# Reciprocal square roots as one power on GpSimd, and sigmoids as tanh, in a two-layer hybrid decoder trunk on eight cores

## The chip, the cores and the metric

One Trainium2 chip, all 8 cores. The same program runs on each core with one sequence of the batch; the cores exchange nothing. The time is the device time of the slowest core in microseconds (us), the median over the runs. Engines: TensorE (PE in the profile), VectorE (DVE), ScalarE (ACT), GpSimd (POOL) and SyncE (SP).

## The reference

The input x is (8, 2048, 1024) in float32; two layers follow one another, each with two sub-layers. `rmsnorm(x, g) = x * rsqrt(mean(x*x) + EPS) * g` with EPS = 1e-6.

```python
for l in range(2):
    h = rmsnorm(x, norm_mix_pre[l]); proj = h @ w_in[l]     # split into q k v g_ret sc_b sc_c sc_x cf_a cf_b gate_logits
    o = head_groupnorm(retention_chunkwise(rotary(q), rotary(k) / 8, v))   # 4 heads, chunks of 128 positions
    y_ret = (silu(g_ret) * o) @ w_ret_out[l]
    y_sc = (sc_b * causal_dwconv(sc_c * sc_x, 3 taps)) @ w_sc_out[l]
    c = causal_dwconv(cf_a * sigmoid(cf_b), 31 taps) + cf_conv_b[l]
    y_cf = silu(layernorm(c, cf_ln_g[l], cf_ln_b[l])) @ w_cf_out[l]
    gates = sigmoid(gate_logits)                            # three gates of 1024 channels
    merged = gates[0] * y_ret + gates[1] * y_sc + gates[2] * y_cf
    x = x + rmsnorm(merged @ w_o[l], norm_mix_post[l])
    h = rmsnorm(x, norm_ffn_pre[l])
    gate, val = split(causal_dwconv(h @ w_up[l], 3 taps))
    x = x + rmsnorm((silu(gate) * val) @ w_down[l], norm_ffn_post[l])
```

Every rmsnorm, the layernorm and the per-head norm need a reciprocal square root; the conformer branch and the three gates need a sigmoid.

## The kernel before, in words

The residual X stays in SBUF. Each layer works on two halves of 1024 positions for the mixing sub-layer (loop `hf`) and on four quarters of 512 positions for the FFN (loop `qt`). There is no scheduler that reorders: every engine executes its instructions in the order in which the Python code writes them, and the class `Sched` (lines 27 to 146) puts a semaphore wait ahead of an instruction for each datum that another engine (or ACT, DVE and POOL themselves) must have finished. `AR.pop` (line 268) puts a barrier over all engines, so stages of a half do not overlap.

A half of the mixing sub-layer runs through these stages, and all four halves (two layers, two halves) look alike:

1. `prenorm` (line 434): squares and sums of 8 token tiles on ACT, a mean, the reciprocal root of a [128, 8] tile, a scaling on DVE, transposes on PE.
2. q and k with rotary position (lines 494 to 519).
3. Retention (lines 535 to 626): 8 chunks of 128 positions. `ret_front(i)` computes v and g (16 matmuls), Silu of g, the scores, the outputs of 4 heads, the state update, the heads' mean and variance (`bn_stats`, `bn_aggr`), adds EPS (line 605), takes the reciprocal root of a [128, 4] tile (line 606), multiplies mean and root (line 607), and normalises the heads with four ACT instructions (line 610). `ret_tail` transposes the result. A chunk asks for 7 banks of PSUM (`pf()`, six banks in rotation, line 341), so the next chunk's score and output banks are those that this chunk's normalisation still reads.
4. The short convolution (lines 631 to 676).
5. The conformer branch: `cf_a * sigmoid(cf_b)` (lines 701, 702), diagonal 31-tap weights built by DVE (`dg31_build`, line 704), the convolution on PE, and a layernorm over channels in two steps of 512 positions (loop of line 729). There the variance is one row, [1, 512], on a single partition; `POW` (line 740) gives its reciprocal root, line 741 multiplies, two float32 matmuls spread both rows over 128 partitions, and Silu on ACT ends it (line 751).
6. The gates (lines 764 to 790): for 8 column blocks, 2 position blocks and 3 branches, 12 matmuls, a sigmoid on ACT and a product on DVE.
7. The output projection with `postnorm` (lines 797 to 808): 8 token tiles, 16 matmuls each; squares on ACT, a reciprocal root of a [128, 1] tile, then four 128x512 instructions of DVE.

An FFN quarter has `prenorm` on 4 tiles, 22 column blocks of up projection, convolution and Silu, and the down projection with `postnorm` on 4 tiles (44 matmuls each).

`POW` (line 408) is the helper of all reciprocal roots: a Sqrt on ACT and then a reciprocal on DVE. Its 108 uses on small tiles are 32 in the retention, 64 in `postnorm` and 12 in `prenorm`; 8 more are on [1, 512] rows. ACT holds one function table at a time; an ACT_TABLE_LOAD stands ahead of an instruction whose function is not in it (52 of them carry line 410, that of Sqrt, and 57 carry line 384, that of the helper `ACT`).

GpSimd does nothing but issue the weight DMAs (`issue_block`, line 351, and `wd_maybe`, line 864), each of which waits until its ring slot has been read.

Of the kernel before, what the change touches and what calls it, by code (L numbers as in the profile page):

```python
# [6 lines left out]
F32 = mybir.dt.float32  # L7
BF16 = mybir.dt.bfloat16
AF = mybir.ActivationFunctionType
ALU = mybir.AluOpType  # L10

D = 1024
# [3 lines left out]
EPS = 1e-6  # L16
# [276 lines left out]
def build(n_layers=NL, dbg=()):  # L293
    nc = bass.Bass("TRN2", target_bir_lowering=False)
# [10 lines left out]
    S = Sched(nc)  # L305
# [7 lines left out]
    IDB = nc.alloc_sbuf_tensor("IDB", [128, 128], BF16)  # L313
    ONEC = nc.alloc_sbuf_tensor("ONEC", [128, 2], BF16)
    ONER = nc.alloc_sbuf_tensor("ONER", [1, 128], F32)
    RS = nc.alloc_sbuf_tensor("RS", [128, 2, 128], F32)
    RB = nc.alloc_sbuf_tensor("RB", [128, 2, 128], BF16)
    PH = nc.alloc_sbuf_tensor("PH", [128, 4, 2], BF16)
# [2 lines left out]
    SM_ = nc.alloc_sbuf_tensor("SMALL", [128, 64], F32)  # L321
# [4 lines left out]
    ident_f = CST[:, C_ID:C_ID + 128]  # L326
# [56 lines left out]
    def ACT(out, in_, func, r, w, **kw):  # L383
        S.op("act", lambda e: e.activation(out=out, in_=in_, func=func, **kw), r, w)  # L384

    def TT(out, in0, in1, op, r, w):
        S.op("dve", lambda e: e.tensor_tensor(out=out, in0=in0, in1=in1, op=op), r, w)  # L387

    def TS(out, in0, s1, s2, op0, op1, r, w):
        if op1 is None:  # L390
            S.op("dve", lambda e: e.tensor_scalar(out=out, in0=in0, scalar1=s1, scalar2=None, op0=op0), r, w)  # L391
        else:
            S.op("dve", lambda e: e.tensor_scalar(out=out, in0=in0, scalar1=s1, scalar2=s2, op0=op0, op1=op1), r, w)

    def STT(out, in0, sc, in1, op0, op1, r, w):
        S.op("dve", lambda e: e.scalar_tensor_tensor(out=out, in0=in0, scalar=sc, in1=in1, op0=op0, op1=op1), r, w)  # L396
# [9 lines left out]
        S.pe([(lambda e, o=o, a=a: e.transpose(out=o, in_=a, identity=IDB[:])) for (o, a) in specs], r, w)  # L406

    def POW(out, in0, r, w):
        tag = w[0] + "~sq"
        S.op("act", lambda e: e.activation(out=out, in_=in0, func=AF.Sqrt), r, [tag])  # L410
        S.op("dve", lambda e: e.reciprocal(out=out, in_=out), [tag], w)  # L411

    def MEMSET(ap, val, w):
        S.op("dve", lambda e: e.memset(ap, val), [], w)
# [10 lines left out]
    for q4 in range(4):  # L425
        S.dma("sp", lambda e, q4=q4: e.dma_start(
            out=X[:, q4 * 4:(q4 + 1) * 4, :],
            in_=x_d[q4 * 512:(q4 + 1) * 512, :].rearrange("(a p) d -> p a d", p=128)),
            "x%d" % q4, writes=["x%d" % (q4 * 4 + a) for a in range(4)])
    CP(IDB[:], ident_f, ["cst"], ["idb"])  # L430
    MEMSET(ONEC[:], 1.0 / 512.0, ["onec"])
    MEMSET(ONER[:], 1.0, ["oner"])

    def prenorm(l, tiles, gcol, HTv, hn_alloc, hn_res):
        nt = len(tiles)
# [19 lines left out]
                else:  # L455
                    TS(dst, p, PV[:, gcol + kc:gcol + kc + 1], None, ALU.mult, None, [pr, "pv"], res)

    def postnorm(tt, Y, Yr, tmpR):
        junk = tmpR["junk"]
        for h in range(2):  # L460
            ACT(junk, Y[h], AF.Square, [Yr[h]], ["junk", "ss2_%d" % h], accum_out=SM_[:, 32 + h:33 + h])
        TT(SM_[:, 34:35], SM_[:, 32:33], SM_[:, 33:34], ALU.add, ["ss2_0", "ss2_1"], ["ms2"])
        TS(SM_[:, 35:36], SM_[:, 34:35], 1.0 / D, EPS, ALU.mult, ALU.add, ["ms2"], ["ms2b"])
        POW(SM_[:, 36:37], SM_[:, 35:36], ["ms2b"], ["rstd2"])
        for h in range(2):
            t, tr = tmpR["t"].get()
            STT(t, Y[h], SM_[:, 36:37], GBC[:, h * 512:(h + 1) * 512], ALU.mult, ALU.mult, [Yr[h], "rstd2", "gbc"], [tr])
            TT(X[:, tt, h * 512:(h + 1) * 512], X[:, tt, h * 512:(h + 1) * 512], t, ALU.add, ["x%d" % tt, tr], ["x%d" % tt])

    for l in range(n_layers):  # L470
        S.dma("sp", lambda e, l=l: e.dma_start(out=PV[:], in_=pv_d[l]), "pv", writes=["pv"])
        for hf in range(2):
# [21 lines left out]
            for which in ("q", "k"):  # L494
                W, wr = wblock(l, which)
                dstT = QT if which == "q" else KT
                for pt in range(2):
                    rp, rr = ropeR.get()
                    S.dma("sp", lambda e, rp=rp, src_=rope_d[:, :, T0 + pt * 512:T0 + (pt + 1) * 512].rearrange("t p n -> p t n"): e.dma_start(
                        out=rp, in_=src_),  # L500
# [180 lines left out]
            G = AR.alloc([4, 1054], BF16)  # L681
# [4 lines left out]
            for j in range(4):  # L686
                W, wr = wblock(l, "cf%d" % j)
                if hf == 0:
                    MEMSET(G[:, j, 0:30], 0.0, ["g%dh" % j])
                else:  # L690
                    CP(G[:, j, 0:30], GH[:, j, :], ["gh%d" % j], ["g%dh" % j])
                for pt in range(2):
                    htr = ["ht%d_%d" % (kc, pt) for kc in range(8)]
                    p2 = []
                    for b in range(2):
                        p, pr = pf()
                        MM([(p, W[:, kc, b * 128:(b + 1) * 128], HT[:, kc, pt * 512:(pt + 1) * 512], kc == 0, kc == 7)
                            for kc in range(8)], htr + [wr], [pr])
                        p2.append((p, pr))
                    sb, sbr = sbR.get()  # L700
                    ACT(sb, p2[1][0], AF.Sigmoid, [p2[1][1]], [sbr])
                    TT(G[:, j, 30 + pt * 512:30 + (pt + 1) * 512], p2[0][0], sb, ALU.mult, [p2[0][1], sbr], ["g%d_%d" % (j, pt)])
                CP(GH[:, j, :], G[:, j, 1024:1054], ["g%d_1" % j, "g%dh" % j], ["gh%d" % j])
            def dg31_build(j):
                dg, dgr = DG31R.get()
                for k in range(31):
                    sc_ap = PV[:, PV_CFW + j * 31 + k:PV_CFW + j * 31 + k + 1]
                    TS(dg[:, k, :], ident_f, sc_ap, None, ALU.mult, None, ["cst", "pv"], [dgr + "_%d" % k])
                return dg, dgr

            dgc = dg31_build(0)
            for j in range(4):
                dgn = dg31_build(j + 1) if j + 1 < 4 else None
                dg, dgr = dgc
# [14 lines left out]
            for pt in range(2):  # L729
# [16 lines left out]
                for j in range(4):  # L746
# [5 lines left out]
                        scale=PV[:, PV_LNG + j:PV_LNG + j + 1], bias=PV[:, PV_LNB + j:PV_LNB + j + 1])  # L752
# [11 lines left out]
            for f in range(8):  # L764
                Wgb, wgr_ = wblock(l, "gb%d" % f)
                wbr_ = wgr_
                Wg_ = Wgb[:, 0, 0:3072].rearrange("p (k n) -> p k n", n=384)
                Wb_ = Wgb[:, 0, 3072:4608].rearrange("p (k n) -> p k n", n=384)
                for pt in range(2):
                    sl = slice(pt * 512, (pt + 1) * 512)  # L770
                    htr = ["ht%d_%d" % (kc, pt) for kc in range(8)]
                    m, mr = mR.get()
                    for b in range(3):
                        pg_, pgr_ = pf()
                        MM([(pg_, Wg_[:, kc, b * 128:(b + 1) * 128], HT[:, kc, sl], kc == 0, kc == 7) for kc in range(8)],
                           htr + [wgr_], [pgr_])
                        py_, pyr_ = pf()
                        MM([(py_, Wb_[:, k4, b * 128:(b + 1) * 128], AB[b][:, k4, sl], k4 == 0, k4 == 3) for k4 in range(4)],
                           [ABn[b] + str(pt), wbr_], [pyr_])
                        sgm, sgmr = sgR.get()  # L780
                        ACT(sgm, pg_, AF.Sigmoid, [pgr_], [sgmr])
                        if b == 0:
                            TT(m, py_, sgm, ALU.mult, [pyr_, sgmr], [mr])
                        else:
                            tm, tmr = tmR.get()
                            TT(tm, py_, sgm, ALU.mult, [pyr_, sgmr], [tmr])
                            if b == 1:
                                TT(m, m, tm, ALU.add, [mr, tmr], [mr])
                            else:
                                TT(MT[:, f, sl], m, tm, ALU.add, [mr, tmr], ["mt%d" % pt])  # L790
# [6 lines left out]
            tmpR = {"junk": AR.alloc([512], BF16), "t": Rot("pnt", [512], F32, 2)}  # L797
            for i in range(8):
                tt = hf * 8 + i
                pt = i // 4  # L800
                tok = slice(i * 128, (i + 1) * 128)
                Y, Yr = [], []
                for h, (Wo, wor) in enumerate(((Wo0, wo0r), (Wo1, wo1r))):
                    p, pr = pf()
                    MM([(p, MT[:, kc, tok], Wo[:, kc, :], kc == 0, kc == 7) for kc in range(8)], ["mt%d" % pt, wor], [pr])
                    Y.append(p)
                    Yr.append(pr)
                postnorm(tt, Y, Yr, tmpR)
            AR.pop()
            AR.pop()  # L810
            if l == 0 and hf == 0:
# [7 lines left out]
        for qt in range(4):  # L819
# [62 lines left out]
            tmpR = {"junk": AR.alloc([512], BF16), "t": Rot("pnt", [512], F32, 2)}  # L882
            for a in range(4):
                tt = qt * 4 + a
                tok = slice(a * 128, (a + 1) * 128)
                Y, Yr = [], []
                for h in range(2):
                    p, pr = pf()
                    MM([(p, ACTT[:, kc, tok], WD[:, kc, h * 512:(h + 1) * 512], kc == 0, kc == NFF - 1) for kc in range(NFF)],
                       ["actt%d" % kc for kc in range(NFF)] + ["wd"], [pr])  # L890
                    Y.append(p)
                    Yr.append(pr)
                postnorm(tt, Y, Yr, tmpR)
            if l == n_layers - 1:
                S.dma("sp", lambda e, qt=qt: e.dma_start(
                    out=out_d[qt * 512:(qt + 1) * 512, :].rearrange("(a p) d -> p a d", p=128),
# [25 lines left out]
```

How the kernel before makes its waits and increments, by code:

```python
                    def body(eng):  # L130
                        for waits, fn, inc in self.prog[eng_name]:
                            for d, v in waits:
                                eng.wait_ge(sems[d], v)
                            if fn is None:
                                continue
                            ins = fn(eng)
                            if inc is not None:
                                kind, name, n = inc
                                ins.then_inc(sems[name] if kind == "eng" else sems["dma:" + name], n)
```

## Time and profile before

| quantity | before |
|---|---|
| device time, median of 3 runs (lowest 3402.18) | 3403.13 us |
| the profiled execution's span, slowest core (core 6) | 3394.3 us |
| spans of the 8 cores | 3382.3 to 3394.3 us |
| mean granted TensorE clock | 0.90 |
| PE busy | 2760.2 us (81%) |
| DVE busy | 1414.1 us (42%) |
| ACT busy | 1030.6 us (30%) |
| POOL busy | 151.2 us (4%) |

The profiled execution has only its span; the median of the runs is 8.8 us longer, which is what lies around the first and the last instruction. "L410" is line 410 of the kernel. A row of the timeline has the start and the duration in us, then engine, line, operation, output<-input, shapes and a count, and in brackets the idle time of the engine just ahead of it with what ended it. A granted clock of 1.0 is 2.4 GHz for TensorE, 0.5 is 1.2 GHz.

### The profile page before, as it was taken

How to read it: one execution, taken by the hardware profiler on the slowest of the kernel's cores; microseconds unless marked ns; L12 is line 12 of the kernel's file. 1: busy time of each engine (PE TensorE's matmuls, PEld its weight loads, DVE VectorE, ACT ScalarE, POOL GpSimd, SP SyncE). 2: the span in 40 equal slices, each digit the busy share in tenths (PEclk: the TensorE clock that was granted, in tenths of full speed). 3: DMA queues.
4: the chain of work that ended last, by engine and by line, in shares of the span. 5: the costliest groups of instructions: out<-in, count | busy, mean ns of one | idle time of the engine just before them, and what ended most of it. 6: DMA issues, size and time to landing. Idle time of an engine off the chain costs nothing.

```text
span 3394.3 us, 41546 instructions; the slowest of 8 cores (3382.3 to 3394.3 us)
## 1 busy us (share of the span) xinstructions
PE 2760.2 (81%) x12476; PEld 1257.4 (37%) x12724; DVE 1414.1 (42%) x4445; ACT 1030.6 (30%) x1825; POOL 151.2 (4%) x290
## 2 busy tenths in 40 slices
PE   3688796697897979898966879777879796979797
PEld 1333343343343434343432324333324343434343
DVE  3423445424454343434343334553334543434343
ACT  1421322422223232323234132323132332323232
POOL 0000000000001000000000000000000010101010
PEclk9899897798898989898977979888989898989898
DMA  6030333030427552525231204231114292626251
GB/s 177 16 54 13 76 66 70 2 67 1 87 49 125 87 87 50 89 49 94 52 72 21 47 13 92 38 72 35 33 37 81 44 167 58 112 51 106 56 100 44
DMA packets 51274, 219.60 MB, mean 65 GB/s; under 512 B 5104, under 2 KB 5360, under 8 KB 43888
## 3 DMA queue, kind: packets, MB, share of 16 engines
q0 software_dynamic: 41184, 187.71, 31.3%
q1 hardware_dynamic: 9872, 29.21, 2.6%
q8 instruction: 109, 1.79, 0.2%
q14 instruction: 109, 0.89, 0.1%
HBM read 396.21 MB, written 8.39 MB: 119 GB/s over the span
## 4 chain that ended last, share of the span: by engine, by line
PE 71%; DVE 11%; issue 7%; ACT 6%; DMA 3%; DVEq 0%; SPq 0%; ACTq 0%; POOLq 0%
PE PSF L402 70%; ACT arena L384 4%; DVE arena L387 2%; DVE arena L396 2%; DVE arena L391 2%; DMA RING<-wst 1%; PE PSB L406 1%; DVE RS L396 1%; ACT HT L384 1%; DVE arena L411 1%; DMA PVt<-pv 1%; DMA out<-X 1%; DVE SMALL L599 1%; ACT SMALL L410 1%; DVE SMALL L411 0%
## 5 line engine op out<-in xcount | busy, mean ns | idle before, releaser
L402 PE MATMUL PSF<-HT,RING 128*128 128x512 bf16 x6016 | 1418.1, 387 | 72.9 <-ACT arena L384 33.0
L384 ACT ACTIVATE arena<-PSF 128x512 bf16<-128x512 f32 (+2 forms) x1024 | 610.2, 597 | 1533.2 <-PE PSF L402 1236.3
L402 PE MATMUL PSF<-arena 128*128 128x512 bf16 (+2 forms) x3796 | 859.9, 372 | 167.3 <-DVE arena L387 68.8
L402 PEld LDWEIGHTS PSF<-HT,RING 128*128 128x128 bf16 x6144 | 608.3, 99 | 825.9 <-issue 130.3
L387 DVE TENSOR_TENSOR arena<-PSF,arena 128x512 f32<-128x512 f32 (+1 forms) x592 | 403.3, 690 | 679.4 <-PE PSF L402 447.4
L402 PEld LDWEIGHTS PSF<-arena 128*128 128x128 bf16 (+1 forms) x3868 | 368.2, 98 | 614.3 <-issue 189.3
L391 DVE TENSOR_SCALAR arena<-CST,PVt 128x128 bf16<-128x128 f32 x1600 | 330.5, 279 | 68.0 <-PE PSF L402 68.0
L406 PE MATMUL PSB<-IDB,arena 128*128 128x128 bf16 x704 | 94.6, 298 | 300.3 <-DVE arena L391 243.9
L356 POOL DMA_DIRECT2D RING<-wst x264 | 139.5, 529 | 3166.6 <-PE PSF L402 1501.1
L399 DVE COPY FH<-arena 128x2 bf16<-128x2 bf16 x352 | 60.5, 172 | 375.0 <-ACT arena L384 373.8
L402 PE MATMUL PSF<-arena,RING 128*128 128x512 bf16 x752 | 196.0, 380 | 0.8
L406 PEld LDWEIGHTS PSB<-IDB,arena 128*128 128x128 bf16 x704 | 70.3, 134 | 331.5 <-issue 320.7
L387 DVE TENSOR_TENSOR arena<-arena 128x512 f32<-128x512 f32 (+1 forms) x192 | 133.0, 693 | 71.6 <-ACT arena L384 54.7
L402 PE MATMUL PSF<-RING,HT 128*128 128x512 bf16 x492 | 144.4, 455 | 2.6 <-issue 2.1
L410 ACT ACT_TABLE_LOAD x52 | 66.7, 1283 | 174.4 <-DVE SMALL L391 160.1
L384 ACT ACT_TABLE_LOAD x57 | 73.1, 1283 | 138.0 <-DVE arena L387 67.0
L402 PE MATMUL PSF<-RING,arena 128*128 128x512 bf16 x500 | 110.5, 379 | 0.6
L402 PEld LDWEIGHTS PSF<-arena,RING 128*128 128x128 bf16 x768 | 75.6, 99 | 92.6 <-issue 3.5
L384 ACT ACTIVATE arena<-PSF,PVt 128x512 bf16<-128x512 f32 x64 | 40.5, 683 | 217.3 <-PE PSF L402 206.4
L387 DVE TENSOR_TENSOR SMALL<-SMALL 128x1 f32<-128x1 f32 x64 | 10.0, 156 | 216.3 <-ACT arena L384 216.3
L396 DVE SCALAR_TENSOR_TENSOR arena<-PSF,SMALL,GBC 128x512 f32<-128x512 f32 x128 | 95.7, 748 | 7.3 <-DVE SMALL L411 1.4
L387 DVE TENSOR_TENSOR X<-X,arena 128x512 f32<-128x512 f32 x128 | 88.6, 693 | 14.0 <-DVE arena L396 0.9
(49 smaller groups left out, 845.1 us busy)
## 6 DMA issues: line engine op xcount, KB each, us to landing
RING<-wst POOLq DMA_DIRECT2D x192, 512.0 KB, 5.5
RING<-wst POOLq DMA_DIRECT2D x32, 1152.0 KB, 8.3
RING<-wst POOLq DMA_DIRECT2D x24, 1024.0 KB, 7.9
RING<-wst POOLq DMA_DIRECT2D x16, 768.0 KB, 6.4
arena<-wst POOLq DMA_DIRECT2D x22, 512.0 KB, 9.7
X<-x SPq DMA_DIRECT2D x4, 2048.0 KB, 20.6
arena<-rope SPq DMA_DIRECT2D x16, 512.0 KB, 8.5
out<-X SPq DMA_DIRECT2D x4, 2048.0 KB, 7.0
```

Source lines behind the costliest of these rows:

```text
L356: S.dma("pool", lambda e: e.dma_start(out=RING[:, s, 0:cols].rearrange("p (a b) -> p a b", b=512), in_=wst_d[l, :, o:o + cols].rearrange(" ...
L384: S.op("act", lambda e: e.activation(out=out, in_=in_, func=func, **kw), r, w)
L387: S.op("dve", lambda e: e.tensor_tensor(out=out, in0=in0, in1=in1, op=op), r, w)
L391: S.op("dve", lambda e: e.tensor_scalar(out=out, in0=in0, scalar1=s1, scalar2=None, op0=op0), r, w)
L396: S.op("dve", lambda e: e.scalar_tensor_tensor(out=out, in0=in0, scalar=sc, in1=in1, op0=op0, op1=op1), r, w)
L399: S.op("dve", lambda e: e.tensor_copy(out=out, in_=in_), r, w)
L402: S.pe([(lambda e, o=o, a=a, b=b, s0=s0, s1=s1: e.matmul(o, lhsT=a, rhs=b, start=s0, stop=s1)) for (o, a, b, s0, s1) in specs], r, w)
L406: S.pe([(lambda e, o=o, a=a: e.transpose(out=o, in_=a, identity=IDB[:])) for (o, a) in specs], r, w)
L410: S.op("act", lambda e: e.activation(out=out, in_=in0, func=AF.Sqrt), r, [tag])
L411: S.op("dve", lambda e: e.reciprocal(out=out, in_=out), [tag], w)
L599: S.op("dve", lambda e, o_=SM_[:, 40 + h * 6:46 + h * 6], i_=obank(h): e.bn_stats(out=o_, in_=i_), [obr(h)], ["bst%d" % h])
```

## The change

`POW` becomes one GpSimd instruction, `tensor_tensor` with the power operation, that raises the input to -0.5; the exponent comes from a constant tile MHALF of [128, 512]. Each sigmoid becomes a tanh of half the argument: sigmoid(z) = (tanh(z/2) + 1)/2. The product then is `(tanh + 1) * y` in one `scalar_tensor_tensor` and is twice the wanted value. For the conformer branch the factor is taken back in the convolution's diagonal weights (times 0.5); for the gates it stays, and the norm behind the output projection takes it out, with 4 * EPS in place of EPS.

```diff
+    MHALF = nc.alloc_sbuf_tensor("MHALF", [128, 512], F32)
...
     def POW(out, in0, r, w):
-        tag = w[0] + "~sq"
-        S.op("act", lambda e: e.activation(out=out, in_=in0, func=AF.Sqrt), r, [tag])
-        S.op("dve", lambda e: e.reciprocal(out=out, in_=out), [tag], w)
+        P, n = in0.shape
+        S.op("pool", lambda e: e.tensor_tensor(out=out, in0=in0, in1=MHALF[0:P, 0:n], op=ALU.pow), list(r) + ["mhalf"], w)
...
+    MEMSET(MHALF[:], -0.5, ["mhalf"])
...
-    def postnorm(tt, Y, Yr, tmpR):
+    def postnorm(tt, Y, Yr, tmpR, eps):
...
-        TS(SM_[:, 35:36], SM_[:, 34:35], 1.0 / D, EPS, ALU.mult, ALU.add, ["ms2"], ["ms2b"])
+        TS(SM_[:, 35:36], SM_[:, 34:35], 1.0 / D, eps, ALU.mult, ALU.add, ["ms2"], ["ms2b"])
...
-                    ACT(sb, p2[1][0], AF.Sigmoid, [p2[1][1]], [sbr])
-                    TT(G[:, j, 30 + pt * 512:30 + (pt + 1) * 512], p2[0][0], sb, ALU.mult, [p2[0][1], sbr], ["g%d_%d" % (j, pt)])
+                    ACT(sb, p2[1][0], AF.Tanh, [p2[1][1]], [sbr], scale=0.5)
+                    STT(G[:, j, 30 + pt * 512:30 + (pt + 1) * 512], sb, 1.0, p2[0][0], ALU.add, ALU.mult, [p2[0][1], sbr], ["g%d_%d" % (j, pt)])
...
-                    TS(dg[:, k, :], ident_f, sc_ap, None, ALU.mult, None, ["cst", "pv"], [dgr + "_%d" % k])
+                    TS(dg[:, k, :], ident_f, sc_ap, 0.5, ALU.mult, ALU.mult, ["cst", "pv"], [dgr + "_%d" % k])
...
-                        ACT(sgm, pg_, AF.Sigmoid, [pgr_], [sgmr])
+                        ACT(sgm, pg_, AF.Tanh, [pgr_], [sgmr], scale=0.5)
...
-                            TT(m, py_, sgm, ALU.mult, [pyr_, sgmr], [mr])
+                            STT(m, sgm, 1.0, py_, ALU.add, ALU.mult, [pyr_, sgmr], [mr])
...
-                            TT(tm, py_, sgm, ALU.mult, [pyr_, sgmr], [tmr])
+                            STT(tm, sgm, 1.0, py_, ALU.add, ALU.mult, [pyr_, sgmr], [tmr])
...
-                postnorm(tt, Y, Yr, tmpR)
+                postnorm(tt, Y, Yr, tmpR, 4.0 * EPS)
...
-                postnorm(tt, Y, Yr, tmpR)
+                postnorm(tt, Y, Yr, tmpR, EPS)
```

## Rows read from the trace of the kernel before

**Rows 1.** The page: busy time by engine, and the chain that ended last.
```profile
PE 2760.2 (81%) x12476; PEld 1257.4 (37%) x12724; DVE 1414.1 (42%) x4445; ACT 1030.6 (30%) x1825; POOL 151.2 (4%) x290
...
PE 71%; DVE 11%; issue 7%; ACT 6%; DMA 3%; DVEq 0%; SPq 0%; ACTq 0%; POOLq 0%
```
**Rows 2.** Windows (retention, layernorm, gates, projection): PE, PEld, DVE, ACT, POOL busy; clock; DMA.
```profile
92.00:190.00 98.00, 58.37 (x279) 27.93 (x282) 42.05 (x167) 46.97 (x80) 1.05 (x2) 0.76 0.05 9
...
330.00:371.00 41.00, 16.64 (x36) 5.14 (x36) 19.89 (x22) 16.05 (x20) 1.05 (x2) 0.59 0.03 9
...
371.00:493.00 122.00, 121.42 (x554) 55.22 (x564) 53.85 (x78) 29.34 (x48) 3.69 (x7) 1.00 0.45 87
493.00:532.00 39.00, 28.54 (x130) 12.80 (x131) 26.93 (x59) 14.03 (x42) 0.53 (x1) 0.91 0.15 28
```
**Rows 3.** Timeline of one retention chunk, from the variance to the factors.
```profile
134.58 0.17 DVE L391 TENSOR_SCALAR SMALL<-SMALL 128x4 f32<-128x4 f32 x1
...
134.88 1.28 ACT L410 ACT_TABLE_LOAD   x1 [5.16 <-DVE SMALL L391]
...
136.18 0.20 ACT L410 ACTIVATE SMALL<-SMALL 128x4 f32<-128x4 f32 x1
136.48 0.18 DVE L411 RECIPROCAL SMALL<-SMALL 128x4 f32<-128x4 f32 x1 [1.73 <-ACT SMALL L410]
136.77 0.16 DVE L396 SCALAR_TENSOR_TENSOR SMALL<-SMALL 128x4 f32<-128x4 f32 x1
```
**Rows 4.** Groups by line and form: the scores' matmuls (busy, mean ns; idle before).
```profile
L402 PE MATMUL PSF<-arena 64*128 64x128 bf16 x128 | 9.4, 222 | 62.3 <-ACT arena L384 62.3
```
**Rows 5.** Timeline of a layernorm step: its reciprocal root.
```profile
333.17 0.68 DVE L396 SCALAR_TENSOR_TENSOR arena<-PSF,arena 1x512 f32<-1x512 f32 x1 [22.96 <-ACT arena L384]
333.93 1.28 ACT L410 ACT_TABLE_LOAD   x1 [0.87 <-DVE arena L396]
335.22 0.63 ACT L410 ACTIVATE arena<-arena 1x512 f32<-1x512 f32 x1
335.95 3.34 DVE L411 RECIPROCAL arena<-arena 1x512 f32<-1x512 f32 x1 [2.10 <-ACT arena L410]
339.40 0.68 DVE L396 SCALAR_TENSOR_TENSOR arena<-arena 1x512 f32<-1x512 f32 x1
```
**Rows 6.** Timeline of the output projection: its first root; DVE on two later tiles.
```profile
498.96 1.28 ACT L410 ACT_TABLE_LOAD   x1 [0.60 <-DVE SMALL L393]
...
512.09 0.15 DVE L393 TENSOR_SCALAR SMALL<-SMALL 128x1 f32<-128x1 f32 x1
...
512.65 0.16 DVE L411 RECIPROCAL SMALL<-SMALL 128x1 f32<-128x1 f32 x1 [0.40 <-ACT SMALL L410]
512.91 0.75 DVE L396 SCALAR_TENSOR_TENSOR arena<-PSF,SMALL,GBC 128x512 f32<-128x512 f32 x1
...
516.09 0.15 DVE L393 TENSOR_SCALAR SMALL<-SMALL 128x1 f32<-128x1 f32 x1
```
**Rows 7.** Groups by line and form: GpSimd's weight issue and one of its four MEMSETs.
```profile
L356 POOL DMA_DIRECT2D RING<-wst x264 | 139.5, 529 | 3166.6 <-PE PSF L402 1501.1 <-ACT arena L384 454.5 <-DVE arena L391 386.4
...
L294 POOL MEMSET const-float32-1.0<- 128x1 f32 x1 | 0.1, 98 | 0.0
```
**Rows 8.** Timeline, second layernorm step's end: Silu's table load, DVE's wait, the sigmoid's load.
```profile
361.88 1.28 ACT L384 ACT_TABLE_LOAD   x1 [8.39 <-DVE arena L387]
...
364.09 1.29 DVE L387 TENSOR_TENSOR arena<-PSF,arena 128x512 f32<-128x512 f32 x2 [0.30 <-ACT arena L384]
...
371.21 1.28 ACT L384 ACT_TABLE_LOAD   x1 [4.01 <-PE PSF L402]
```
**Rows 9.** Groups by line and form: DVE's products with one and with two operations.
```profile
L387 DVE TENSOR_TENSOR arena<-PSF,arena 128x512 f32<-128x512 f32 x320 | 217.1, 689 | 358.6 <-PE PSF L402 304.4 <-ACT arena L384 34.3 <-DMA arena<-rope 17.5
...
L396 DVE SCALAR_TENSOR_TENSOR arena<-PSF,SMALL,GBC 128x512 f32<-128x512 f32 x128 | 95.7, 748 | 7.3 <-DVE SMALL L411 1.4
```

## The prediction

> **What bounds the kernel now.** I read the page first. TensorE is busy for 81% of the span and holds 71% of the chain that ended last, ACT 6%, DVE 11% [rows 1]. A change that touches ACT, DVE and GpSimd alone can therefore gain only where TensorE stands still, so I cut the span into stages. The gates have TensorE busy for 121.42 of 122 us at full clock: nothing done to their sigmoids can show. The retention has it busy for 58.37 of 98 us, the layernorm 16.64 of 41, the output projection 28.54 of 39 [rows 2]. In these three a reciprocal root lies on the path:
>
> - *Retention.* In the timeline of a chunk the variance is ready at 134.58 + 0.17 = 134.75, and the instruction that multiplies mean and root starts at 136.77: 2.02 us, of which 1.28 is a table load that begins only after the wait for the variance [rows 3]. Four ACT instructions with these factors follow, and the next chunk's scores wait for them, because their banks are the ones still being read: 62.3 us of idle TensorE before 32 groups of score matmuls, 1.95 us each [rows 4]. A chunk's root is thus in a ring that closes once a chunk. That idle time is also the ceiling of what a shorter root can give.
> - *Layernorm.* The timeline shows one serial chain with nothing beside it: variance done at 333.17 + 0.68 = 333.85, next instruction at 339.40, so 5.55 us, of which load 1.28, Sqrt 0.63 and a reciprocal of 3.34 on a single partition [rows 5]. There are 8 such steps.
> - *Output projection.* DVE is the bound, not TensorE: its tiles come every 516.09 - 512.09 = 4.00 us, and inside one DVE waits only for the root. From 512.24 to 512.91 that is 0.67 us [rows 6]. There are 32 such tiles. The first of each half also has a table load of 1.28 us in front of it.
>
> **The change part by part.** Every root becomes one GpSimd instruction between the same two DVE instructions. Two hand-overs stay, DVE to GpSimd and back. From the end of the variance at 134.75 to ACT's start at 134.88 a hand-over takes 0.13, from Sqrt's end at 136.38 to the reciprocal at 136.48 it takes 0.10 [rows 3]; I take 0.24 for both. What no row shows is the power itself. GpSimd does nothing but issue weights at 0.53 us each and a few MEMSETs at 0.10 us [rows 7]. So I name two unknowns, x for a small tile and R for the [1, 512] row, and bound each.
>
> *x*: below, the MEMSET, 0.10; above, the longest fixed price of an instruction in these rows, a table load, 1.28. I take 0.5, what GpSimd needs to handle a DMA issue, the only real work it does here.
>
> *R*: below, 0.68, what one plain pass over the same row costs DVE [rows 5]. Above, 50 us: each element as dear as an instruction of its own, 512 x 0.098 [rows 7]. Between them stands the reciprocal, 3.34 us or 6.5 ns an element, the nearest row for a function that is worked out step by step [rows 5]. A power is a logarithm, a product and an exponential, so I count three of them: R = 3.2 x 3.34 = 10.7 us. This is a guess with a factor of five on either side, and it decides the case.
>
> The sum, with (at the lower end; at the upper end) behind each:
>
> - Retention: 32 x (0.24 + 0.5 - 2.02) = -41 us (-54; -16). The ceiling of 62 us is not reached.
> - Projection: 32 x (0.24 + 0.5 - 0.67) = +2; four table loads fewer, 4 x 1.28 = -5. Together -3 (-16; +22).
> - Ends of the 8 FFN quarters and 12 prenorms: one exposed root each, the same +0.07 each: +1 (-7; +17). The quarters' other 24 roots lie under TensorE's matmuls.
> - Layernorm: 8 x (0.24 + 10.7 - 5.55) = +43 (-37; +358).
> - Table loads of Silu in the layernorm: the load at 361.88 makes DVE wait 0.30 for a free buffer, with a similar pause behind it; about 0.6 a step, 8 x 0.6 = -5, provided tanh and Silu share a table [rows 8]. The load ahead of the gates' first sigmoid, at 371.21, is passed by TensorE and worth nothing.
> - The products: `scalar_tensor_tensor` costs 748 ns where `tensor_tensor` costs 689 [rows 9]. 224 of them gain 0.06 us each, 13 us of DVE time, beside a TensorE that is full in the gates [rows 2]: nothing. The same 0.06 bounds the second operation in the diagonal weights: 31 in the one build per half that nothing covers, 4 x 31 x 0.06 = 7 us at the most; I take nothing.
> - The GpSimd queue: a power stands behind the weight issues written ahead of it. In every stage with a root those wait for slots read in an earlier stage, and the barriers at the ends of stages held GpSimd's later issues back already. One issue in front of a power would cost its 0.53 us once a half [rows 7].
>
> Sum: -41 - 3 + 1 + 43 - 5 = -5 us. Against the profiled span of 3394.3 that is 3389; what lies around it, 8.8 us to the median of 3403.1, does not change. I forecast **3398 us**: what the retention gains the layernorm gives back.
>
> **The rivals.**
>
> *The row power is long (ends slower).* The layernorm's chain has no cover, so each microsecond of R is paid 8 times. The sum crosses 2% (68 us; about what a measurement of this kernel can tell from no change) at R = 10.7 + 73/8 = 20 us, 39 ns an element. At R = 27, half of the upper bound, the sum is -5 + 8 x 16.3 = +125: **3528 us**. For it: a power worked out in software on one partition of 128, where even the reciprocal of VectorE costs 3.34 us against 0.68 for a plain pass. Against it: nothing in the trace but the distance from 3.34.
>
> *Both powers are cheap (faster by over 2%).* With x = 0.25 and R = 3.34 the small tiles give 0.25 x 84 = 21 us more (32 + 32 + 20 exposed uses) and the rows 8 x 7.4 = 59 more: -85, **3318 us**. The 2% are reached at R below some 5 us with x = 0.25. For it: the MEMSET's 0.10 us says that GpSimd can be quick to start.
>
> *Small powers are dear.* At x = 1.28 the retention keeps 16 of its 41 us and the projection's period grows from 4.00 to 4.85 us; with R = 10.7 the sum is -5 + 84 x 0.78 = +60: **3463 us**, still within 2%.
>
> *The table does not stay.* If tanh and Silu lie in different tables, the loads at the stage borders remain. Silu and sigmoid do lie in different ones: the load at 371.21 follows Silu's without a Sqrt between [rows 8]. Those loads are under TensorE's matmuls except in the layernorm's first step, so this costs 3 us at the most, **3401 us**.
>
> **How the numbers follow.** R is spread over a factor of fifty, so I weigh its logarithm. R between 5 and 20 us, with small or large x, holds 0.42 (the forecast, and the dear small powers and the lasting tables within it). R above 20 holds 0.40. Both cheap holds 0.18. Range: below, the cheap case, 3320; above, R = 40, -5 + 8 x 29.3 = +229, 3630. Within the likeliest case alone (R of 5 to 20) it is 3350 to 3470.
>
> **What the changed profile would show.** Right or wrong at a glance: the duration of GpSimd's power at [128, 4] and at [1, 512]. If the retention step is right, the score matmuls' idle time falls from 1.95 us a chunk to about 0.7 and the chunk's period by 1.3 us, with no table load inside. If the layernorm step is right, its windows of 41 us (two steps) grow by about 10 us. The projection's period should stay at 4.0 to 4.1 us, and the gates' window at 122 us. The forecast is wrong if R is under 5 or over 20 us, if the retention shortens but TensorE then waits elsewhere in the chunk, or if a power is seen to wait behind a weight issue.

## The result, and the profile after

The changed kernel takes 4004.9 us against 3402.65 us for the kernel before (medians): a ratio of 1.177, 95% interval 1.175 to 1.179. It is slower by 602 us. The forecast was 3398 us with a range up to 3630 us, so the time lies far outside. In some executions the cores of a die show a lower TensorE clock and the time is longer; the ratios in this document leave these out.

The page of the changed kernel, answering to [rows 1], shows where the time sits: TensorE's busy time is about what it was (2760.2 us before), GpSimd's has gone from 151.2 to 896.1 us, and GpSimd, which was on no part of the chain, now holds 18% of it.

```profile
span 4000.6 us, 41751 instructions; the slowest of 8 cores (3987.5 to 4000.6 us)
...
PE 2776.2 (69%) x12724; PEld 1255.4 (31%) x12724; DVE 1368.9 (34%) x4330; ACT 864.1 (22%) x1601; POOL 896.1 (22%) x406
...
PE 63%; POOL 18%; DVE 8%; ACT 4%; issue 4%; DMA 3%; SPq 0%; DVEq 0%; ACTq 0%; POOLq 0%
PE PSF L403 62%; POOL arena L411 16%; ACT arena L385 3%; DVE arena L388 2%; DVE arena L397 1%; POOL SMALL L411 1%; PE PSB L407 1%; DMA RING<-wst 1%; DVE arena L392 1%; DVE RS L397 1%; ACT HT L385 1%; DVE arena L394 1%; DMA PVt<-pv 1%; DMA out<-X 1%; DMA arena<-rope 1%
```

The groups by line and form of the changed kernel (busy us, mean ns; idle time before) give the price of the new instruction at its four sizes, and who waits for it:

```profile
L411 POOL TENSOR_TENSOR arena<-arena,MHALF 1x512 f32<-1x512 f32 x8 | 657.2, 82154 | 367.2 <-DVE arena L397 367.2
L411 POOL TENSOR_TENSOR SMALL<-SMALL,MHALF 128x4 f32<-128x4 f32 x40 | 40.4, 1011 | 402.5 <-DVE SMALL L392 312.2 <-DVE SMALL L394 90.3
L411 POOL TENSOR_TENSOR SMALL<-SMALL,MHALF 128x1 f32<-128x1 f32 x64 | 34.9, 545 | 523.7 <-DVE SMALL L394 523.7
L411 POOL TENSOR_TENSOR SMALL<-SMALL,MHALF 128x8 f32<-128x8 f32 x4 | 6.6, 1643 | 69.5 <-DVE SMALL L394 69.5
...
L403 PE MATMUL PSF<-arena,ONER 1*128 1x512 f32 x32 | 30.0, 1089 | 683.1 <-POOL arena L411 683.1
...
L403 PE MATMUL PSF<-arena 64*128 64x128 bf16 x128 | 9.4, 222 | 47.3 <-ACT arena L385 47.3
...
L385 ACT ACT_TABLE_LOAD x1 | 1.3, 1283 | 16.6 <-DMA X<-x 16.6
```

One [1, 512] row takes 82.15 us. The small tiles lie on a straight line with it: 0.545, 1.011 and 1.643 us for 1, 4 and 8 elements of a partition are some 0.39 us plus 0.157 us an element, and from 8 to 512 elements the slope is (82.154 - 1.643) / 504 = 0.160 us. TensorE stands still 683.1 us ahead of the layernorm's spreading matmuls, in 8 steps; in the kernel before it was 68.5:

```profile
L402 PE MATMUL PSF<-arena,ONER 1*128 1x512 f32 x32 | 30.0, 1088 | 68.5 <-DVE arena L411 68.5
```

The last line of the changed kernel's groups is what the change was for: 108 of 109 table loads are gone.

The timeline of a layernorm step of the changed kernel, answering to [rows 5], has nothing beside the power:

```profile
329.04 0.68 DVE L397 SCALAR_TENSOR_TENSOR arena<-PSF,arena 1x512 f32<-1x512 f32 x1 [22.95 <-ACT arena L385]
329.87 82.17 POOL L411 TENSOR_TENSOR arena<-arena,MHALF 1x512 f32<-1x512 f32 x1 [79.69 <-DVE arena L397]
412.14 0.68 DVE L397 SCALAR_TENSOR_TENSOR arena<-arena 1x512 f32<-1x512 f32 x1 [82.42 <-POOL arena L411]
...
412.18 3.75 PE L403 MATMUL PSF<-arena,ONER 1*128 1x512 f32 x4 [83.73 <-POOL arena L411]
```

From the end of the variance (329.72) to the next instruction it is 82.42 us, where it was 5.55. Eight times the difference, 615 us, is more than the whole loss. The timeline of a retention chunk, answering to [rows 3], shows the gain that the forecast expected, if smaller, and that of the output projection, answering to [rows 6], a small loss:

```profile
135.14 1.01 POOL L411 TENSOR_TENSOR SMALL<-SMALL,MHALF 128x4 f32<-128x4 f32 x1 [9.64 <-DVE SMALL L392]
...
136.26 0.16 DVE L397 SCALAR_TENSOR_TENSOR SMALL<-SMALL 128x4 f32<-128x4 f32 x1 [1.38 <-POOL SMALL L411]
```

```profile
660.48 0.15 DVE L394 TENSOR_SCALAR SMALL<-SMALL 128x1 f32<-128x1 f32 x1
660.84 0.54 POOL L411 TENSOR_TENSOR SMALL<-SMALL,MHALF 128x1 f32<-128x1 f32 x1 [3.65 <-DVE SMALL L394]
...
661.49 0.75 DVE L397 SCALAR_TENSOR_TENSOR arena<-PSF,SMALL,GBC 128x512 f32<-128x512 f32 x1 [0.85 <-POOL SMALL L411]
...
664.67 0.15 DVE L394 TENSOR_SCALAR SMALL<-SMALL 128x1 f32<-128x1 f32 x1
```

In the retention DVE waits 1.38 us for the root, against 2.02 from variance to factors before. In the projection it waits 0.85, against 0.67, and its tile period is 664.67 - 660.48 = 4.19 us against 4.00.

The next table cuts the spans at the ends of the 116 reciprocal roots, summed over the four halves, in us, one profiled execution of each kernel (the kernels of the last four columns follow below). The second stretch ends with the first row power of each half, the third with the second one. The FFN is counted from the first root of a layer's first quarter to the first root of the next layer or, in the last layer, to its last root.

| stretch | before | after | rows as before | tanh alone | retention alone | rows spread |
|---|---|---|---|---|---|---|
| retention, 4 x 7 chunk periods | 323.7 | 304.8 | 305.5 | 321.1 | 303.3 | 305.8 |
| last chunk to first layernorm root | 620.6 | 928.2 | 630.4 | 619.4 | 621.3 | 596.3 |
| first to second layernorm root | 69.7 | 376.7 | 69.4 | 69.7 | 69.4 | 50.8 |
| second layernorm root to first tile of projection | 574.6 | 570.0 | 570.5 | 574.3 | 575.3 | 576.3 |
| projection, 4 x 7 tile periods | 112.7 | 117.6 | 117.5 | 112.7 | 112.8 | 117.5 |
| FFN of both layers | 1352.6 | 1357.1 | 1353.9 | 1351.5 | 1353.1 | 1356.4 |

The two stretches with the row powers grow by 307.6 and 307.0 us, 76.8 us a power. Everything else together moves by a few tens of us. Each column is the slowest core's; the 630.4 of "rows as before" is peculiar to cores 6 and 7 of that execution, its other six cores take 617.6 to 621.5 us there.

### The profile page after: what moved, and what is told of

Read it like the earlier page. It is cut to its first block, busy times and chain, and to the rows that moved or that the text cites. A ratio compares the mean times of both kernels' runs of the same rounds, so it can differ in the third digit from the quotient of the medians.

```text
span 4000.6 us, 41751 instructions; the slowest of 8 cores (3987.5 to 4000.6 us)
## 1 busy us (share of the span) xinstructions
PE 2776.2 (69%) x12724; PEld 1255.4 (31%) x12724; DVE 1368.9 (34%) x4330; ACT 864.1 (22%) x1601; POOL 896.1 (22%) x406
## 4 chain that ended last, share of the span: by engine, by line
PE 63%; POOL 18%; DVE 8%; ACT 4%; issue 4%; DMA 3%; SPq 0%; DVEq 0%; ACTq 0%; POOLq 0%
PE PSF L403 62%; POOL arena L411 16%; ACT arena L385 3%; DVE arena L388 2%; DVE arena L397 1%; POOL SMALL L411 1%; PE PSB L407 1%; DMA RING<-wst 1%; DVE arena L392 1%; DVE RS L397 1%; ACT HT L385 1%; DVE arena L394 1%; DMA PVt<-pv 1%; DMA out<-X 1%; DMA arena<-rope 1%
## 5 line engine op out<-in xcount | busy, mean ns | idle before, releaser
L403 PE MATMUL PSF<-HT,RING 128*128 128x512 bf16 x6144 | 1432.6, 388 | 63.1 <-ACT arena L385 31.9
L403 PE MATMUL PSF<-arena 128*128 128x512 bf16 (+3 forms) x3868 | 862.0, 371 | 149.1 <-DVE arena L388 69.2
L411 POOL TENSOR_TENSOR arena<-arena,MHALF 1x512 f32<-1x512 f32 x8 | 657.2, 82154 | 367.2 <-DVE arena L397 367.2
L403 PE MATMUL PSF<-arena,ONER 1*128 1x512 f32 x32 | 30.0, 1089 | 683.1 <-POOL arena L411 683.1
L388 DVE TENSOR_TENSOR arena<-PSF,arena 128x512 bf16<-128x512 f32 (+1 forms) x368 | 248.1, 690 | 298.4 <-PE PSF L403 189.8
L411 POOL TENSOR_TENSOR SMALL<-SMALL,MHALF 128x1 f32<-128x1 f32 (+2 forms) x108 | 81.9, 758 | 995.7 <-DVE SMALL L394 683.5
L397 DVE SCALAR_TENSOR_TENSOR arena<-arena,PSF 128x512 f32<-128x512 f32 (+1 forms) x224 | 154.2, 688 | 375.7 <-PE PSF L403 278.6
L403 PEld LDWEIGHTS PSF<-arena,ONER 1*128 1x128 f32 x32 | 9.3, 319 | 696.9 <-issue 696.9
L385 ACT ACTIVATE arena<-arena,PVt 128x512 bf16<-128x512 f32 x32 | 26.0, 813 | 720.5 <-DVE arena L388 720.5
```

The costliest lines, as they stand in the source:

```text
L403: S.pe([(lambda e, o=o, a=a, b=b, s0=s0, s1=s1: e.matmul(o, lhsT=a, rhs=b, start=s0, stop=s1)) for (o, a, b, s0, s1) in specs], r, w)
L411: S.op("pool", lambda e: e.tensor_tensor(out=out, in0=in0, in1=MHALF[0:P, 0:n], op=ALU.pow), list(r) + ["mhalf"], w)
```

## The experiments

**Rows as before.** The suspected cost undone alone: the 8 rows go back to Sqrt and reciprocal, the rest of the change stays.

```diff
     def POW(out, in0, r, w):
         P, n = in0.shape
+        if n == 512:
+            tag = w[0] + "~sq"
+            S.op("act", lambda e: e.activation(out=out, in_=in0, func=AF.Sqrt), r, [tag])
+            S.op("dve", lambda e: e.reciprocal(out=out, in_=out), [tag], w)
+            return
         S.op("pool", ...
```

> The changed kernel, with the 8 [1, 512] rows of the layernorm put back on Sqrt and reciprocal; every other root stays a power on GpSimd, and tanh stays. Theory: the row power (82.15 us against a root of 5.55 us from variance to next instruction) is the whole loss, 8 x (82.5 - 5.55) = 615 us, and the rest of the change is a small gain of some 20 us (the retention's chunks 0.6 to 0.7 us shorter, the output projection's tiles 0.19 us longer): 3375 to 3392 us, ratio to the kernel before 0.992 to 0.997. Rival: the small powers cost as much as they save: 3395 to 3410 us. Second rival: a part of the loss came from elsewhere (tanh, a colder TensorE clock behind the long stand-still): over 3420 us.

Measured: ratio 0.996 to the kernel before (0.994 to 0.998), a gain of some 14 us. The loss is gone entirely, so the rows were all of it, and tanh, which stays in this version, had no part in it. TensorE waits for the rows as long as in the kernel before:

```profile
L403 PE MATMUL PSF<-arena,ONER 1*128 1x512 f32 x32 | 30.0, 1088 | 68.2 <-DVE arena L414 68.2
```

This run alone can't rule out a colder clock behind the long stand-still, which would go with the rows. The changed kernel's trace does: its spreading matmuls take 1089 ns each, 1088 before, the gates behind the layernorm run at a granted clock of 0.99, against 1.00 before [rows 2], and the stretch that holds them takes 570.0 us against 570.5 in this run, which has no such stand-still. The window of the gates:

```profile
517.00:640.00 123.00, 123.00 (x562) 55.40 (x563) 52.43 (x76) 27.52 (x47) 4.81 (x9) 0.99 0.47 89
```

The small gain that remains lies inside the forecast, at its slow end: the retention gives 18 us, the projection takes 5 back.

**A product in place of the row's power.** Same engine, same operands, same row; the layernorm's reciprocal root is left out.

```diff
-        S.op("pool", lambda e: e.tensor_tensor(out=out, in0=in0, in1=MHALF[0:P, 0:n], op=ALU.pow), ...
+        S.op("pool", lambda e: e.tensor_tensor(out=out, in0=in0, in1=MHALF[0:P, 0:n], op=(ALU.mult if n == 512 else ALU.pow)), ...
```

> The changed kernel, with the power of the 8 [1, 512] rows replaced by a plain product of the same two operands on the same engine (the layernorm's root is left out). Theory: it is the power's arithmetic that takes 160 ns an element, so the product takes between 0.7 and 5 us and the time falls to 3340 to 3385 us. Rival: GpSimd is slow on a row of one partition whatever the operation: the row stays near 82 us and the time near 4005 us.

Measured: 3350.2 us, a single run. The group of the row in this kernel:

```profile
L411 POOL TENSOR_TENSOR arena<-arena,MHALF 1x512 f32<-1x512 f32 x8 | 10.0, 1251 | 362.1 <-DVE arena L397 362.1
```

The same 512 elements take 1.25 us as a product and 82.15 as a power. It is neither the engine nor the single partition that is slow, but the function: 2.4 ns an element against 160.

**The row spread over partitions.** Positions go on partitions: narrow matmuls give mean and mean square as [128, 4], the power runs on that, and a matrix of ones (ONER, now [128, 128]) times a diagonal matrix turns the factors back into [128, 512].

```diff
-                MM([(pm[0:1, :], ONEC[:, 0:1], CB[:, j, sl], j == 0, j == 3) for j in range(4)], ...
+                MM([(pm[:, g:g + 1], CB[:, j, pt * 512 + g * 128:pt * 512 + (g + 1) * 128], ONEC[:, 0:1], j == 0, j == 3)
+                    for g in range(4) for j in range(4)], ...
...
-                POW(rowC[0:1, :], rowB[0:1, :], ["rowB"], ["rowC"])
+                POW(LNS[:, 8:12], LNS[:, 4:8], ["rowB"], ["rowC"])
...
+                for g in range(4):
+                    TS(DR[:, g * 128:(g + 1) * 128], ident_f, LNS[:, 8 + g:9 + g], None, ALU.mult, None, ...
+                    ACT(DN[:, g * 128:(g + 1) * 128], ident_f, AF.Copy, ..., scale=LNS[:, 12 + g:13 + g])
...
-                MM([(pr_, ONER[0:1, :], rowC[0:1, :], True, True)], ["oner", "rowC"], [prr])
+                MM([(pr_, ONER[:], DR, True, True)], ["oner"] + ["dr%d" % g for g in range(4)], [prr])
```

> The changed kernel, with the layernorm's statistics laid over 128 partitions: 32 one-column matmuls per step give mean and mean square as [128, 4], the power runs on [128, 4], and two diagonal matrices with a matrix of ones spread the factors again. Theory: the power costs 0.385 us plus 0.157 us per element of a partition, whatever the number of partitions, so it falls from 82.15 to 1.01 us; the step's chain from statistics to the spreading matmul falls from about 7.0 us in the kernel before to 3 to 4 us, and the time to 3345 to 3375 us, ratio 0.983 to 0.992. Rival: the cost goes by the number of all elements, so that the same 512 elements again take 80 us: near 4000 us. Second rival: the narrow matmuls and the diagonals eat the gain: 3380 to 3400 us.

Measured: ratio 0.985 to the kernel before (0.982 to 0.987, from two runs), a gain of some 52 us (3402 x 0.0154). The timeline of a step of this kernel:

```profile
325.51 0.94 PE L403 MATMUL PSF<-ONEC,arena 128*128 128x1 bf16 x32
...
326.93 0.24 ACT L385 ACTIVATE arena<-PSF 128x4 f32<-128x4 f32 x2
327.27 0.16 DVE L397 SCALAR_TENSOR_TENSOR arena<-PSF,arena 128x4 f32<-128x4 f32 x1 [22.14 <-ACT arena L385]
327.58 1.03 POOL L411 TENSOR_TENSOR arena<-arena,MHALF 128x4 f32<-128x4 f32 x1 [78.17 <-DVE arena L397]
328.72 0.16 DVE L397 SCALAR_TENSOR_TENSOR arena<-arena 128x4 f32<-128x4 f32 x1 [1.28 <-POOL arena L411]
328.80 0.87 DVE L392 TENSOR_SCALAR arena<-CST,arena 128x128 f32<-128x128 f32 x4
...
329.81 3.75 PE L403 MATMUL PSF<-arena,ONER 128*128 128x512 f32 x4 [3.35 <-DVE arena L392]
```

The same 512 roots, four on each of 128 partitions, take 1.03 us. From the statistics' first ACT instruction (326.93) to the spreading matmul (329.81) it is 2.9 us; in the kernel before, from the variance's start alone, 333.17, to the instruction behind the root, 339.40, it was 6.2 us [rows 5]. So the price goes by elements per partition, and the second rival falls too: this version is faster than the kernel before and the changed one. Not all of the 52 us is the power's: in the table above the two stretches with the layernorm's roots give 43, the narrow statistics matmuls included, the retention 18, and the projection takes 5 back.

**Tanh alone.** The other half of the change by itself: all roots on Sqrt and reciprocal.

```diff
     def POW(out, in0, r, w):
-        P, n = in0.shape
-        S.op("pool", lambda e: e.tensor_tensor(out=out, in0=in0, in1=MHALF[0:P, 0:n], op=ALU.pow), list(r) + ["mhalf"], w)
+        tag = w[0] + "~sq"
+        S.op("act", lambda e: e.activation(out=out, in_=in0, func=AF.Sqrt), r, [tag])
+        S.op("dve", lambda e: e.reciprocal(out=out, in_=out), [tag], w)
```

> The kernel before with only the sigmoids replaced (tanh, the products with the factor two, the halved weights, 4 EPS); all roots stay on Sqrt and reciprocal. Theory: the sigmoids' loads and products lie under TensorE's matmuls, so nothing moves: 3395 to 3406 us. Rival: the products of two operations cost time: over 3410 us. The number of table loads tells by the way whether tanh and Silu share a table: then the load ahead of the gates goes, 105 or fewer against 109 before.

Measured: 3397.4 us, ratio 0.9986 (0.9975 to 0.9997): some 5 us, which no stretch of the table shows in one place. The groups of this kernel:

```profile
L392 DVE TENSOR_SCALAR arena<-CST,PVt 128x128 bf16<-128x128 f32 x1104 | 232.3, 279 | 0.0
...
L397 DVE SCALAR_TENSOR_TENSOR arena<-arena,PSF 128x512 f32<-128x512 f32 x192 | 132.0, 688 | 282.8 <-PE PSF L403 276.6 <-ACT arena L385 6.2
L394 DVE TENSOR_SCALAR arena<-CST,PVt 128x128 bf16<-128x128 f32 x496 | 98.3, 280 | 67.3 <-PE PSF L403 67.3
...
L385 ACT ACT_TABLE_LOAD x53 | 68.0, 1283 | 121.7 <-DVE arena L388 67.0 <-PE PSF L403 38.4 <-DMA X<-x 15.6
L411 ACT ACT_TABLE_LOAD x52 | 66.7, 1283 | 173.1 <-DVE SMALL L392 158.7 <-DVE SMALL L394 7.5 <-DVE arena L397 6.9
```

The product of two operations takes 688 ns, the plain one took 689 [rows 9], and the diagonal weights with a second factor 280 against 279. The table loads fall from 109 to 105: the four ahead of the gates are gone, so tanh and Silu are in one table, and the four cost nothing to speak of: the stretch that holds them goes from 574.6 to 574.3 us, since TensorE worked past them.

**The retention's power alone.** The kernel before with only the 32 roots of the retention on GpSimd.

```diff
     def POW(out, in0, r, w):
+        P, n = in0.shape
+        if n != 4 or w[0] != "grstd":
+            ...
+            return
+        S.op("pool", lambda e: e.tensor_tensor(out=out, in0=in0, in1=MHALF[0:P, 0:n], op=ALU.pow), list(r) + ["mhalf"], w)
```

> The kernel before with only the retention's 32 roots as powers on GpSimd; sigmoids, layernorm rows, prenorm and postnorm are as before. Theory: the whole gain of the small powers sits in the retention's ring (2.02 us from variance to factors become 1.26 to 1.38), so the time is 20 us under the kernel before, that is 3378 to 3385 us against 3402, ratio 0.993 to 0.9955, as good as or better than with all small roots on GpSimd (0.996). Rival: the gain needs the table to stay loaded everywhere, and alone it is under 10 us: 3392 us or more.

Measured: ratio 0.9964 (0.9948 to 0.9981), the same as with all the small powers. The stretch of the retention falls from 323.7 to 303.3 us and nothing else moves (table above), so in the profile the ring is the whole gain. By the ratio it is some 12 us (3402 x 0.0036) with an interval of 6 to 18, between theory and rival, and that alone doesn't part the two. The lowest times, 3378.9 us against 3397.3, lie 18 us apart, and so do the cores' spans in the two profiled executions, this run first, then the kernel before:

```profile
die 0 (median of its cores): 3369.2 us, clock 0.903
die 1 (median of its cores): 3371.7 us, clock 0.902
...
die 0 (median of its cores): 3387.2 us, clock 0.902
die 1 (median of its cores): 3388.9 us, clock 0.900
```

That is near the theory's 20 us and beyond the rival's 10.

**One instruction fewer in the projection.** The version with spread rows, and postnorm's sum, scaling and epsilon in one instruction; this also asks what sets the projection's period.

```diff
-            ACT(junk, Y[h], AF.Square, ..., accum_out=SM_[:, 32 + h:33 + h])
-        TT(SM_[:, 34:35], SM_[:, 32:33], SM_[:, 33:34], ALU.add, ["ss2_0", "ss2_1"], ["ms2"])
-        TS(SM_[:, 35:36], SM_[:, 34:35], 1.0 / D, eps, ALU.mult, ALU.add, ["ms2"], ["ms2b"])
+            ACT(junk, Y[h], AF.Square, ..., accum_out=SM_[:, 32 + h:33 + h], scale=1.0 / 32.0)
+        STT(SM_[:, 35:36], SM_[:, 32:33], eps, SM_[:, 33:34], ALU.add, ALU.add, ["ss2_0", "ss2_1"], ["ms2b"])
```

> The kernel with the layernorm's statistics on 128 partitions, and one more edit: postnorm's sum and scaling (two small instructions of VectorE) become one, the factor 1/1024 going into the squares' scale on ScalarE. Theory: the output projection's tile period is VectorE's own chain, root included, so a power that made it 4.19 us against 4.00 can be paid back there: the period falls by about 0.25 to 3.94 us, 28 periods by 7 us, and the time to 3335 to 3345 us, ratio to the kernel before 0.980 to 0.983. Rival: TensorE or the banks of PSUM set that period; it stays at 4.19 and the time near 3350 us.

Measured: 3339.0 us, ratio to the kernel before 0.982 (0.981 to 0.984): the fastest of all. Two tiles of the projection in its timeline, DVE alone:

```profile
497.37 0.75 DVE L397 SCALAR_TENSOR_TENSOR arena<-PSF,SMALL,GBC 128x512 f32<-128x512 f32 x1 [0.85 <-POOL SMALL L411]
498.23 0.69 DVE L388 TENSOR_TENSOR X<-X,arena 128x512 f32<-128x512 f32 x1
498.83 0.75 DVE L397 SCALAR_TENSOR_TENSOR arena<-PSF,SMALL,GBC 128x512 f32<-128x512 f32 x1
499.69 0.69 DVE L388 TENSOR_TENSOR X<-X,arena 128x512 f32<-128x512 f32 x1
500.29 0.15 DVE L397 SCALAR_TENSOR_TENSOR SMALL<-SMALL 128x1 f32<-128x1 f32 x1
501.29 0.75 DVE L397 SCALAR_TENSOR_TENSOR arena<-PSF,SMALL,GBC 128x512 f32<-128x512 f32 x1 [0.85 <-POOL SMALL L411]
```

The period is 501.29 - 497.37 = 3.92 us, against 4.19: one small DVE instruction less, one step of the period less. Over the 28 periods of the table's row it is 110.6 us against 117.5, 6.9 less where 7 was forecast. DVE's own chain, the wait for the root included, sets it.

## Why the prediction was wrong, point by point

The mechanism, its place and its sign were on the list ("the row power is long", with a chance of 0.40 against 0.42 for the case put first); the size was off, of that rival too, which named 3528 us.

1. *R, the row power.* This is the step that failed: "R = 3.2 x 3.34 = 10.7 us". It measured 82.15 us. Worse than the guess was its upper bound, "each element as dear as an instruction of its own", 50 us. The bound took a MEMSET, 98 ns [rows 7], as the price of an instruction; a MEMSET works nothing out. An element of the power alone costs 160 ns. A bound must come from a reason why the cost can't be greater, and no row of the kernel before held one: GpSimd computed nothing there. With an open upper end the range would have had to be open as well.
2. *x, the small power.* 0.5 us was right for [128, 1] (0.545), by luck, since it was the price of a DMA issue, and half of what [128, 4] takes (1.011). The forecast took one value for 1, 4 and 8 elements though it gave the row a price per element; a price per element in both would have set them apart. The 12 prenorms, on [128, 4] and [128, 8], cost 9 us instead of 1.
3. *The hand-overs.* 0.24 us for both became 0.25 to 0.37 in the timelines above: the chunk has 1.38 us of wait for 1.01 us of power.
4. *The retention.* The ring and the absence of a table load in it held; the ceiling was not reached. The idle time ahead of the scores fell from 62.3 to 47.3 us, 1.95 to 1.48 a chunk rather than to 0.7, as points 2 and 3 would have it: 32 x (1.38 - 2.02) = -20 us instead of -41.
5. *The projection.* That DVE is its bound held, and the run with one sum confirmed it; the period grew by 0.19 us instead of 0.07.
6. *Products, gates, queue, tables.* Products, gates and queue gave nothing, as forecast. The table loads of Silu in the layernorm were put at -5 us and gave about -2: in the 8 steps, from the root's reader to the end of the next variance or, in the second step, to the gates' first matmul, it is 88.9 us in the changed kernel's trace and 91.1 in that of the kernel before. The rival "the table does not stay" falls: one load is left.

With the measured sizes the forecast's own sum comes out: layernorm 8 x (82.47 - 5.55) = +615; retention 32 x (1.39 - 2.02) = -20; projection 32 x (0.855 - 0.67) - 4 x 1.28 = +1; the 8 ends of FFN quarters 8 x 0.19 = +1.5, the prenorms 4 x (1.89 - 0.71) + 8 x (1.26 - 0.73) = +9; Silu's loads -2. Together +604, against 602 between the medians and 606 between the two profiled spans. (82.47, 1.39, 0.855, 1.89 and 1.26 are the mean times from the end of a root's input to the start of its reader in the changed kernel's trace; 0.71 and 0.73 are those of the prenorms' two sizes in the kernel before.)

Of the two rules of the Trainium skill weighed there (GPSIMD Engine Reference, sections on performance versus the Vector engine and on pitfalls of Q7 kernels), the one of 2.6 cycles an element for a plain pass holds for a plain pass: its estimate of 1.1 us stands beside 1.25 measured for the product. It says nothing of a power. The other, 4 cycles for each dependent step of float32, was the better warning; 160 ns an element is, at the 1.2 GHz that the Trainium skill gives for GpSimd (same page, section on specifications), an estimate of some 48 such steps.

What the power's 160 ns consist of was not tried, nor whether they depend on the values or the exponent; the eight rows of the changed kernel, with different data, took 82.14 to 82.17 us.

## What to carry to other kernels

Before an operation is moved to an engine that the trace has never shown doing it, measure that one instruction at the largest size in use; a neighbour's price bounds it only if there is a reason. The power's price counts elements along one partition: a [1, 512] row is the worst shape for 512 values, and laying them over 128 partitions took it from 82 to 1 us. Of table loads count those that end a wait on the path, not those in the list: the four ahead of the gates went, and their stretch took as long as before.

## What the hardware showed that was not expected

- A power on GpSimd costs about 0.39 us and 0.157 to 0.160 us for each element of a partition; nearly one line fits 1, 4 and 8 elements on each of 128 partitions and 512 on a single one (82.15 us for [1, 512], 1.01 to 1.03 for [128, 4]). A product of the same row costs 1.25 us.
- The hand-over from VectorE to GpSimd is uneven: in the timelines above 0.15 us (329.72 to 329.87) and 0.21 us (660.63 to 660.84), and in two of the changed kernel's 32 retention chunks 0.61 us (123.88 to 124.49) and 0.55 us (2077.98 to 2078.54).
- `scalar_tensor_tensor` with an immediate number takes 688 ns on 128x512, no more than the plain product's 689; the 748 ns of the same operation in [rows 9] belong to that form of operands, not to the second operation.
